# A delta-rule recurrence on Trainium2: prompt chunks of 32 positions in place of 16, and the number of squaring steps set by the chunk

## The chip, the cores and the metric

The kernel runs as one program on one core of a Trainium2 chip. The metric is the device time of one execution in microseconds (us). Before the change the median of three runs is 2739.01 us (2732.66 to 2741.14).

## The reference, cut to what matters

The program is one inference step of a hybrid decoder layer for a prompt of 256 positions and a sample group of 64 positions (8 sequences of 8 positions). The part that matters here is the RWKV-7 group: 16 heads, each with a 64 x 64 state that is carried over the positions:

```python
def step(S, inp):
    r_t, k_t, v_t, kk_t, a_t, w_t = inp
    sa = jnp.einsum('bhij,bhj->bhi', S, -kk_t)
    S = S * w_t[:, :, None, :] + sa[..., None] * (kk_t * a_t)[:, :, None, :] + v_t[..., None] * k_t[:, :, None, :]
    return S, jnp.einsum('bhij,bhj->bhi', S, r_t)
seq = tuple(jnp.moveaxis(z, 1, 0) for z in (r, k, v, kk, a, decay))
S_T, y = lax.scan(step, wkv0.astype(jnp.float32), seq)
```

The prompt starts from a zero state, each sample sequence from its stored state. Both the outputs y and the last states are returned. Everything else of the layer (projections, sparse attention, cross attention, the experts) stays as it is.

## The kernel before, in words

All arithmetic is in float32. The recurrence is computed in chunks: within a chunk, positions act on each other through a strictly triangular matrix A; outside it, a chunk is a linear map of the 64 x 64 state plus an added term. A prompt chunk has 16 positions (`CP`), a sample chunk 8 (`CS`), so there are 16 prompt chunks in a row, and 8 sample chunks that each have a sequence to themselves.

`rwkv_prepare` (L512) makes the decayed keys and queries with a running sum that restarts at each chunk. `rwkv_core` (L706) does the rest. Its work comes in six groups (`GROUPS`): for each half of the heads the sample tile (tile 2), then prompt tile 0, then prompt tile 1. A prompt group has two quads of four heads and 128 positions, a sample group one quad of eight heads and 64 positions: ten quads in all.

A quad does the following, in this order on TensorE: transposes of its operands into token order (L1046), the chunk matrices A and their kin (L1060, L1075), which VectorE masks (L950, L955; L941, L945 for the sample), a product with the values (L1090, `akv`), and then the inverse (I - A)^-1 applied to two right sides at once. That is the loop `for it in range(nit)`: in each round TensorE makes A^(2^it) times xx (L1090), VectorE adds it to xx (L962), and TensorE squares the power twice, once as it is and once transposed (L1090 too), which ScalarE copies out of PSUM (L877). The next round waits for the add and for the copies. `nit` is 4 in every quad: the first two rounds make two squares, the third one, the last none. A round's matmuls are 128 x 128 in a prompt quad; the sample quad does them as two halves of 64 (L1091, L1092).

Then come the maps: `E` = 4 chunk columns for each half of the tile, so 8 chunks per quad. The map matmuls (L1125) are 64 x 64 tiles with 4 x 64 = 256 columns, those of the added term (L1134) as well, twice as many. Their operands are spread over the chunks with a 0/1 mask (`em4`), by GpSimd (L838: `bx`, `vx`) and by VectorE (L969: `wx`, on which L1134 waits). ScalarE copies the maps out (L885), VectorE the added terms (L976). The quad ends with L1164 (the queries' part) and its copies (L982, L984).

The scan over chunks is laid between these stages by hand: while group g is computed, the state steps of group g - 1 run. Each quad has spots 0 to 7 (spot 0 ahead of the rounds, spots 1 to 4 at the end of rounds 0 to 3, spot 5 between maps and added terms, 6 ahead of L1164, 7 after it), and a group has 16 places (8 per prompt quad, two per spot in a sample quad). Step c of a group stands at odd place 2c + 1. One step is 16 small matmuls for the state (L1025), 16 for the output (L1029), and on VectorE two operations ahead of them (L923, L924) and two behind (L930: the new state; L931: the output). A sample group also has, at even places, the export of the last sequence's state (L1037, copied by L855) and the load of the next (L1017, copied by L915). After the last group, the 8 steps of its chunks run alone, then one export (L1037). `rwkv_finish` (L1189) begins when all engines are through.

Of the kernel before, what the change touches and what calls it, by code (L numbers as in the profile page):

```python
# [15 lines left out]
P = 128  # L16
# [6 lines left out]
HD = 64  # L23
# [6 lines left out]
AT = NH * HD  # L30
IDXW = NH ** -0.5 * HD ** -0.5
CH = 512
CP, CS = 16, 8
PAST, PAGE, NPG = 1024, 128, 8
KEYS = PAST + SS
NEG = -1.0e30
# [20 lines left out]
def consts():  # L57

    p = np.arange(P)
    out = {}  # L60
    ident = np.eye(P, dtype=np.float32)
    bones = (p[:, None] // HD == p[None, :] // HD).astype(np.float32)

    def chunk_masks(m, c):
        s, t = np.arange(m)[:, None], np.arange(m)[None, :]
        same = s // c == t // c
        return np.stack([same & (s < t), same & (s <= t)], 1), same & (t < s)

    ab16, lo16 = chunk_masks(128, CP)
    ab8, lo8 = chunk_masks(64, CS)  # L70
    scan = np.ones(TOK)
    scan[0:SP_:CP] = 0
    scan[SP_::CS] = 0
    em4 = p[:, None] // CP % 4 == np.arange(4)[None, :]
    em8 = p[:, None] % SS // CS == np.arange(8)[None, :]
    pad = lambda a: np.concatenate([a.reshape(a.shape[0], -1), np.zeros((P - a.shape[0], a[0].size))], 0)
    cols = [("ident", ident), ("bones", bones), ("ab16", ab16), ("lo16", lo16), ("ab8", np.tile(ab8, (2, 1, 1))), ("lo8", np.tile(lo8, (2, 1))),
            ("scan", np.broadcast_to(scan, (P, TOK))), ("em4", em4), ("em8", em8)]
    where, at, parts = {}, 0, []
    for n, a in cols:  # L80
        a = a.reshape(P, -1).astype(np.float32)
        where[n] = (at, a.shape[1])
        at += a.shape[1]
        parts.append(a)
    out["c_main"] = np.ascontiguousarray(np.concatenate(parts, 1))

    to_head = np.stack([2 * j + p[:, None] // HD == np.arange(NH)[None, :] for j in range(HP)], 1)
    out["c_heads"] = np.ascontiguousarray(np.concatenate([to_head.reshape(P, -1), pad(to_head.transpose(2, 1, 0))], 1).astype(np.float32))


# [615 lines left out]
def rwkv_core(ph, I, O, R):  # L706
# [13 lines left out]
    with ExitStack() as tmp:  # L720
        al = lambda n, s, d=F32: tmp.enter_context(nc.sbuf_tensor(n, s, d))

        sta = al("sta", [P, 4, HD])
        ends = al("ends", [P, HP, 24])
    wf, xf = R["wf"], R["xf"]
    mts, nns, qys = view(wf, 0, 2, 4, 8, HD), view(wf, 4096, 2, 4, 8, HD), view(wf, 8192, 2, 2, 4, P)
    tm, ab, ak, a1 = view(wf, 10240, 2, 4, P), view(wf, 11264, 4, 2, P), view(wf, 12288, 4, 2, P), view(wf, 13312, 4, P)
# [17 lines left out]
    so_turned, so_read = sem("so_turned"), sem("so_read")  # L745
    so_out = [pool_dma_sem(f"so_out{i}") for i in range(2)]
    cch = sem("core_dve_chain")
    nit = 4
    E = 4
    MAPB, ADDB = (2, 3), (4, 5)  # L750
    QYB, CHB = 6, 7
    SQB = [(2, 3), (4, 5), (6,)]
    ident = cw("ident")
    GROUPS = [(hg, ti) for hg in range(2) for ti in (2, 0, 1)]
    NGR = len(GROUPS)
# [11 lines left out]
    def taken(buf, f, ti, i):  # L767
        if ti == 2:
            return buf[:, f // 2 % 2, 2 * (f % 2) + i, :, :].unsqueeze(2)
        return buf[:, f // 2 % 2, 2 * (f % 2):2 * (f % 2) + 2, 4 * i:4 * i + 4, :]  # L770

    def places(ti, q, spot):
        return (2 * spot, 2 * spot + 1) if ti == 2 else (8 * q + spot,)
# [1 line left out]
    def parts(gi, place):  # L775
# [7 lines left out]
        if ti == 2:  # L783
            if odd:
                yield "step", gi - 1, c
            else:
                if c:
                    yield "export", gi - 1, c - 1
                yield "load", gi - 1, c
        elif odd:  # L790
            yield "step", gi - 1, c
        if place == 15 and ti:
            yield "export", gi - 1, c

    with nc.Block() as block:
        @block.sync
        def _(sp):
# [10 lines left out]
        def _(g):  # L808
# [13 lines left out]
            for k, f0, gi, hg, ti, t0, m, q, hp in quads():  # L822
# [3 lines left out]
                if ti == 2:  # L826
# [5 lines left out]
                                ins.then_inc(bv_spread, 1)  # L832
                    send(gi, range(16))
                    continue
                em = cw("em4").unsqueeze(2).to_broadcast([P, E, P])
                for dst, col in ((bx, 1), (vx, 3)):
                    for p_ in range(2):
                        g.tensor_tensor(dst[:, p_, 0:E, :], tm[:, p_, col, :].unsqueeze(1).to_broadcast([P, E, P]), em, ALU.mult).then_inc(bv_spread, 1)  # L838
# [6 lines left out]
        def _(a):  # L845
# [11 lines left out]
            for k, f0, gi, hg, ti, t0, m, q, hp in quads():  # L857
# [11 lines left out]
                    chain(gi, place)  # L869
                a.wait_ge(akv_made, k + 1)  # L870
                a.activation(xx[:, :, HD:P], bank[0][:, 0:4 * HD].rearrange("t (h j) -> t h j", h=4), ACT.Copy).then_inc(x_begun, 1)
                for it in range(nit - 1):
                    for place in places(ti, q, it + 1):
                        chain(gi, place)
                    for half in range(2 if it < nit - 2 else 1):
                        a.wait_ge(sq_made, ns + 1)
                        a.activation(pw[:, it % 2, half, :, 0:m], bank[SQB[it][half]][:, 0:4 * m].rearrange("t (h s) -> t h s", h=4),  # L877
                                     ACT.Copy).then_inc(sq_read, 1)
                        ns += 1
                for place in places(ti, q, 4) + places(ti, q, 5):  # L880
                    chain(gi, place)
                for f in range(f0, f0 + (2 if ti == 2 else 1)):
                    a.wait_ge(map_made, f + 1)
                    for i in range(2):
                        ins = a.activation(taken(mts, f, ti, i), bank[MAPB[i]][:, :].rearrange("p (a b j) -> p a b j", a=(8 if ti == 2 else 2), j=HD), ACT.Copy)  # L885
# [7 lines left out]
        def _(v):  # L893
# [42 lines left out]
            for k, f0, gi, hg, ti, t0, m, q, hp in quads():  # L936
# [20 lines left out]
                for place in places(ti, q, 0):  # L957
                    chain(gi, place)
                v.wait_ge(x_begun, 2 * k + 2)
                for it in range(nit):  # L960
                    v.wait_ge(xm_made, 4 * k + it + 1)
                    v.tensor_tensor(xx[:, :, :], xx[:, :, :], bank[it % 2][:, :].rearrange("t (h x) -> t h x", h=4), ALU.add).then_inc(x_added, 1)  # L962
                    for place in places(ti, q, it + 1):
                        chain(gi, place)
                    v.wait_ge(x_added, 4 * k + it + 1)
                ne = E if ti < 2 else 8
                em = cw("em4" if ti < 2 else "em8").unsqueeze(2).to_broadcast([P, ne, HD])
# [5 lines left out]
                for f in range(f0, f0 + nf):  # L973
                    v.wait_ge(add_made, f + 1)
                    for i in range(2):
                        ins = v.tensor_copy(taken(nns, f, ti, i), bank[ADDB[i]][:, :].rearrange("p (a b j) -> p a b j", a=(8 if ti == 2 else 2), j=HD))  # L976
# [16 lines left out]
        def _(e):  # L993
# [46 lines left out]
            for k, f0, gi, hg, ti, t0, m, q, hp in quads():  # L1040
# [56 lines left out]
                ins.then_inc(akv_made, 1)  # L1097
                e.wait_ge(ab_read, 6 * k + 6)
                e.wait_ge(x_begun, 2 * k + 2)
                for it in range(nit):  # L1100
                    if it:
                        e.wait_ge(x_added, 4 * k + it)
                        e.wait_ge(sq_read, 5 * k + (2, 4, 5)[it - 1])
                    up = (lambda h: ab[:, h, 0, 0:m]) if it == 0 else (lambda h: pw[:, (it - 1) % 2, 0, h, 0:m])
                    lo = (lambda h: a1[:, h, 0:m]) if it == 0 else (lambda h: pw[:, (it - 1) % 2, 1, h, 0:m])
                    for h in range(4):
# [10 lines left out]
                    for place in places(ti, q, it + 1):  # L1117
                        chain(gi, place)
                e.wait_ge(x_added, 4 * k + 4)
                e.wait_ge(bv_spread, 4 * k + 4)  # L1120
                if ti < 2:
                    for p_ in range(2):
                        for h in (2 * p_, 2 * p_ + 1):
                            for r in (0, 1):
                                ins = e.matmul(half(bank[MAPB[r]][:, 4 * HD * p_:4 * HD * (p_ + 1)], h), half(xx[:, h, 0:HD], r),  # L1125
                                               half(bx[:, p_, 0:E, cols(h)], r), start=True, stop=True)
                    ins.then_inc(map_made, 1)
                    chain(gi, 8 * q + 5)
# [1 line left out]
                    for p_ in range(2):  # L1130
                        for i in range(2):
                            for h in (2 * p_, 2 * p_ + 1):
                                for r in (0, 1):
                                    ins = e.matmul(half(bank[ADDB[r]][:, 4 * HD * p_:4 * HD * (p_ + 1)], h), half(tm[:, p_, 1 + i, cols(h)], r),  # L1134
                                                   half((wx[:, h, 0:E, :], vx[:, p_, 0:E, cols(h)])[i], r), start=(i == 0), stop=(i == 1))
                    ins.then_inc(add_made, 1)
                else:
# [1598 lines left out]
```

## Time and profile before

| | us |
|---|---|
| median of three runs | 2739.01 |
| the three runs | 2732.66, 2739.01, 2741.14 |
| profiled execution | 2731.44 |
| its span | 2729.8 |
| TensorE busy in the span | 2492.3 (91%) |
| VectorE / ScalarE / GpSimd busy | 721.3 / 446.8 / 136.4 |
| mean granted TensorE clock | 0.956 of 2.4 GHz |

The span is counted from the first to the last instruction of the profiled execution. In a timeline, each row has a start, a duration, the engine (PE is TensorE, PEld its weight loads, DVE VectorE, ACT ScalarE, POOL GpSimd), the line of the kernel, the operation, what is written and read, the number of instructions in the run, and in brackets how long the engine had been idle and what released it. Rows of one engine with a count are merged; the start-to-start distance of two PE rows is what the first of them cost TensorE. A matrix product in float32 is two MATMUL instructions.

### The profile page before, as it was taken

What the parts mean: (1) busy time and instruction counts of PE and PEld (TensorE: products, weight loads), DVE (VectorE), ACT (ScalarE), POOL (GpSimd) and SP (SyncE); (2) the same over time, 40 slices, a digit from 0 to 9 for tenths busy, and PEclk for the clock granted to TensorE, in tenths of its full rate; (3) what the DMA queues carried; (4) which work ended last, traced back from release to release, by engine and by line L of the source; (5) the groups of instructions that cost most, each with busy time, mean ns of one, the idle gap of its engine ahead of it and who ended that gap; (6) DMA issues with size and microseconds to landing.
All of it is one profiled execution on the core that took longest, in us unless ns stands there. A gap on an engine that the chain in (4) does not pass through costs nothing. (4 is left out here: it accounts for less than half of the span.)

```text
span 2729.8 us, 34745 instructions
## 1 busy us (share of the span) xinstructions
PE 2492.3 (91%) x13968; PEld 1388.3 (51%) x13968; DVE 721.3 (26%) x1328; ACT 446.8 (16%) x881; POOL 136.4 (5%) x180
## 2 busy tenths in 40 slices
PE   7999999999998978887999877999998999899996
PEld 4656765555555757776445545333343443333332
DVE  1044902121212745554301213021111121111112
ACT  2021013323323322221002220000000000000001
POOL 0000003001110022210000000000000000000000
PEclk9999999999998999997999977999999999999998
DMA  5612353777782211011442123999998999999995
GB/s 171 180 62 86 107 162 101 258 258 262 251 281 101 77 32 21 6 27 43 165 179 99 62 90 145 403 409 405 405 404 362 389 405 391 368 381 405 404 420 236
DMA packets 198790, 615.17 MB, mean 225 GB/s; under 512 B 37566, under 2 KB 113149, under 8 KB 147501
## 3 DMA queue, kind: packets, MB, share of 16 engines
q1 hardware_dynamic: 186045, 572.78, 54.8%
q0 software_dynamic: 10272, 35.96, 4.0%
q10 hardware_dynamic: 2320, 4.23, 0.4%
q8 instruction: 116, 1.90, 0.3%
q14 instruction: 37, 0.30, 0.0%
HBM read 600.66 MB, written 15.01 MB: 226 GB/s over the span
## 5 line engine op out<-in xcount | busy, mean ns | idle before, releaser
L360 PE MATMUL bank<-ht,w 128*128 128x320 f32 (+1 forms) x1888 | 565.1, 441 | 3.7 <-PEq L237 2.6
L2582 PE MATMUL bank<-wexp,fr 128*64 128x512 f32 x2048 | 449.6, 597 | 11.9 <-issue 10.4
L360 PEld LDWEIGHTS bank<-ht,w 128*128 128x128 f32 (+1 forms) x1888 | 341.5, 192 | 140.2 <-issue 29.1
L2582 PEld LDWEIGHTS bank<-wexp,fr 128*64 128x64 f32 x2048 | 146.8, 138 | 299.6 <-issue 298.4
L2635 PE MATMUL bank<-wexp,ut 128*64 128x512 f32 x1024 | 223.5, 594 | 11.5 <-ACT ut L2545 11.0
L2500 DVE TENSOR_TENSOR x<-x,bank 128x512 f32<-128x512 f32 x160 | 110.0, 688 | 390.9 <-PE bank L2594 382.9
L2635 PEld LDWEIGHTS bank<-wexp,ut 128*64 128x64 f32 x1024 | 72.0, 137 | 152.7 <-issue 136.5
L2562 PE MATMUL bank<-oh,hn 128*128 128x256 f32 x512 | 129.4, 396 | 8.1 <-DVE oh L2486 6.8
L1183 PE MATMUL bank<-work,fr 128*128 128x512 f32 x256 | 116.2, 613 | 7.0 <-DMA work<-in_w_out 6.0
L2594 PE MATMUL bank<-ys,sg 128*128 128x512 f32 x256 | 115.8, 606 | 2.0 <-ACT sg L2535 2.0
L2562 PEld LDWEIGHTS bank<-oh,hn 128*128 128x128 f32 x512 | 93.1, 192 | 46.3 <-issue 27.3
L1090 PE MATMUL bank<-work 128*128 128x128 f32 (+1 forms) x640 | 84.4, 287 | 17.0 <-DVE work L950 7.7
L1836 ACT ACTIVATE work<-bank 128x512 f32<-128x512 f32 x128 | 75.8, 597 | 103.0 <-PE bank L1777 102.5
L2545 ACT ACTIVATE ut<-bank 128x512 f32<-128x512 f32 x16 | 9.6, 597 | 498.3 <-PE bank L2625 498.3
L1090 PEld LDWEIGHTS bank<-work 128*128 128x128 f32 x640 | 77.7, 199 | 20.5 <-issue 11.3
L1183 PEld LDWEIGHTS bank<-work,fr 128*128 128x128 f32 x256 | 49.7, 197 | 70.4 <-issue 70.4
L2594 PEld LDWEIGHTS bank<-ys,sg 128*128 128x128 f32 x256 | 47.9, 192 | 69.0 <-issue 66.9
L1777 PEld LDWEIGHTS bank<-cm,work 128*128 128x128 f32 x512 | 61.5, 142 | 42.1 <-issue 14.0
L1777 PE MATMUL bank<-cm,work 128*128 128x128 f32 x512 | 79.1, 277 | 0.5 <-ACT work L1836 0.5
L2493 DVE TENSOR_TENSOR fr<-bank,gx 128x512 f32<-128x512 f32 x64 | 41.2, 686 | 135.3 <-PE bank L2565 135.3
L2548 ACT ACTIVATE ys<-bank 128x512 f32<-128x512 f32 x64 | 33.0, 603 | 225.6 <-PE bank L2635 225.6
L2522 DVE TENSOR_TENSOR u<-u,bank 128x512 f32<-128x512 f32 x16 | 11.0, 687 | 221.7 <-PE bank L2582 221.7
(425 smaller groups left out, 2474.3 us busy)
## 6 DMA issues: line engine op xcount, KB each, us to landing
wexp<-in_w_e SPq DMA_DIRECT2D x384, 1024.0 KB, 11.9
w<-in_w_in SPq DMA_DIRECT2D x29, 2048.0 KB, 8.8
work<-in_cache_k SPq DMA_DIRECT2D x64, 512.0 KB, 5.5
x<-in_cache_v POOLq DMA_DIRECT2D x64, 512.0 KB, 5.5
work<-in_w_out SPq DMA_DIRECT2D x4, 2048.0 KB, 19.6
work<-in_w_out SPq DMA_DIRECT2D x2, 4096.0 KB, 13.3
work<-in_w_cq SPq DMA_DIRECT2D x1, 4096.0 KB, 13.6
ckk<-in_cache_mem_k SPq DMA_DIRECT2D x8, 512.0 KB, 7.7
```

Of the source, the lines that this page charges most:

```text
L360: ins = e.matmul(self.bank[self.bank_no[n]][:width, 0:TOK], self.w[:, c % 2, k, j:j + width], self.ht[:, k, :], start=(k == 0), stop=(k == ...
L1090: return e.matmul(out, lhs, rhs, start=True, stop=True)
L1183: return e.matmul(out[:, :], fr[:, k, t0:t0 + m], w, start=start, stop=stop)
L1777: ins = e.transpose(bank[g % 2][:, n * P:(n + 1) * P], kp[:, 4 * i + n, hp * P:(hp + 1) * P], cw("ident"))
L1836: a.activation(ktr[:, g % 8, :], bank[g % 2][:, :], ACT.Copy).then_inc(ktr_read, 1)
L2493: v.tensor_tensor(xg[buf][:, k:k + 3:2, :], bank[GB[i // 2][i % 2]][:, :].rearrange("p (k s) -> p k s", k=2), S["gx"][:, k:k + 3:2].unsque ...
L2500: v.tensor_tensor(xs, xs, bank[SB[i % 4]][:, :], ALU.add).then_inc(sc_read, 1)
L2548: a.activation(ys[:, CH * c:CH * c + CH], bank[2 + c][:, :], ACT.Copy).then_inc(y_read, 1)
L2562: e.matmul(bank[GB[j][i]][:, QS * y:QS * y + QS], hn[:, t, k * P:(k + 1) * P], oh[:, t, :], start=(t == 0), stop=False)
L2582: ins = e.matmul(half(bank[u // 4], a_), xg[buf][:, kk, P * h + SLOTS * a_:P * h + SLOTS * a_ + SLOTS], w[:, u % RING, a_, DE * k:DE * k + ...
L2594: ins = e.matmul(b[:, :], sg[:, t0:t0 + P], ys[:, CH * c:CH * c + CH], start=True, stop=True)
L2635: ins = e.matmul(half(bank[2 + c], a_), ut[:, f, SLOTS * a_:SLOTS * a_ + SLOTS], w[:, u % RING, a_, CH * c:CH * c + CH], start=(f == 0), s ...
```

## The change

Prompt chunks become 32 positions long. Steps of a prompt group fall from 8 to 4, at places 3, 7, 11 and 15; maps and added terms have `E` = 2 chunk columns per half tile, so 128 columns a matmul in place of 256; the operations that spread or copy them halve in width. The rounds become 5 for prompt tiles and 3 for the sample tile (`NIT`); a quad makes 2 x `NIT` - 3 squares, the third pair and the fourth single one into the banks 2 to 5 again. With five rounds, the fifth has no spot of its own; with three, spot 4 follows the rounds. The state of a step moves from column 64 to column 128 of its PSUM bank (`4 * CP`).

```diff
-CP, CS = 16, 8
+CP, CS = 32, 8
-    em4 = p[:, None] // CP % 4 == np.arange(4)[None, :]
+    em2 = p[:, None] // CP % 2 == np.arange(2)[None, :]
-        ends = al("ends", [P, HP, 24])
+        ends = al("ends", [P, HP, SP_ // CP + 8])
-    nit = 4
-    E = 4
+    NIT = (5, 5, 3)
+    E = HD // CP
-    SQB = [(2, 3), (4, 5), (6,)]
+    SQB = [(2, 3), (4, 5), (2, 3), (4, 5)]
+    def counts():
+        xs, sq = [0], [0]
+        for k, f0, gi, hg, ti, t0, m, q, hp in quads():
+            xs.append(xs[-1] + NIT[ti])
+            sq.append(sq[-1] + 2 * NIT[ti] - 3)
+        return xs, sq
 in parts():
-        elif odd:
-            yield "step", gi - 1, c
+        elif odd and c % (CP // 16) == CP // 16 - 1:
+            yield "step", gi - 1, c // (CP // 16)
 on GpSimd (L838), VectorE (L969):
-                em = cw("em4").unsqueeze(2).to_broadcast([P, E, P])
+                em = cw("em2").unsqueeze(2).to_broadcast([P, E, P])
 on ScalarE:
-                for it in range(nit - 1):
-                    for place in places(ti, q, it + 1):
-                        chain(gi, place)
+                nit = NIT[ti]
+                for it in range(nit - 1):
+                    if it < 3:
+                        for place in places(ti, q, it + 1):
+                            chain(gi, place)
                     for half in range(2 if it < nit - 2 else 1):
                         a.wait_ge(sq_made, ns + 1)
...
-                for place in places(ti, q, 4) + places(ti, q, 5):
-                    chain(gi, place)
+                for spot in range(min(nit, 4), 6):
+                    for place in places(ti, q, spot):
+                        chain(gi, place)
 on TensorE (VectorE's loop alike):
                 for it in range(nit):
                     if it:
-                        e.wait_ge(x_added, 4 * k + it)
-                        e.wait_ge(sq_read, 5 * k + (2, 4, 5)[it - 1])
+                        e.wait_ge(x_added, x_at[k] + it)
+                        e.wait_ge(sq_read, sq_at[k] + min(2 * it, 2 * nit - 3))
...
-                    for place in places(ti, q, it + 1):
+                    if it < 4:
+                        for place in places(ti, q, it + 1):
+                            chain(gi, place)
+                for spot in range(nit + 1, 5):
+                    for place in places(ti, q, spot):
                         chain(gi, place)
-                                ins = e.matmul(half(bank[MAPB[r]][:, 4 * HD * p_:4 * HD * (p_ + 1)], h), half(xx[:, h, 0:HD], r),
+                                ins = e.matmul(half(bank[MAPB[r]][:, E * HD * p_:E * HD * (p_ + 1)], h), half(xx[:, h, 0:HD], r),
                                                half(bx[:, p_, 0:E, cols(h)], r), start=True, stop=True)
```

## Rows read from the trace of the kernel before

**Rows 1.** Busy time by stretch: from:to, length, busy us of each engine, clock, DMA.
```profile
994.80:1056.40 61.60, 50.74 (x692) 44.16 (x689) 33.08 (x79) 15.58 (x29) 13.01 (x15) 1.00 0.17 34
1056.40:1108.50 52.10, 44.93 (x625) 40.70 (x624) 28.35 (x66) 12.38 (x23) 8.76 (x9) 0.97 0.02 4
...
1258.40:1288.30 29.90, 15.05 (x264) 13.87 (x260) 11.64 (x36) 0.59 (x1) 0.73 (x1) 0.56 0.03 5
```
**Rows 2.** Timeline of a quad of prompt tile 1, from round 0 to L1164.
```profile
1062.87 2.92 PE L1090 MATMUL bank<-work 128*128 128x128 f32 x24 [0.56 <-ACT work L871]
...
1065.72 0.68 PE L1025 MATMUL bank<-sta,work 64*64 64x64 f32 x16
1065.83 0.60 ACT L877 ACTIVATE work<-bank 128x512 f32<-128x512 f32 x1 [0.30 <-PE bank L1090]
...
1066.76 2.94 PE L1090 MATMUL bank<-work 128*128 128x128 f32 x24
...
1070.48 2.02 PE L1090 MATMUL bank<-work 128*128 128x128 f32 x16 [0.78 <-ACT work L877]
...
1072.43 0.68 PE L1025 MATMUL bank<-sta,work 64*64 64x64 f32 x16
...
1073.47 1.16 PE L1090 MATMUL bank<-work 128*128 128x128 f32 x8
...
1075.49 1.43 DVE L969 TENSOR_TENSOR x<-work,cm 128x256 f32<-128x256 f32 x4
...
1075.51 1.09 PE L1125 MATMUL bank<-x,work 64*64 64x256 f32 x16 [0.88 <-DVE work L962]
...
1077.22 0.43 PE L1134 MATMUL bank<-x,work 64*64 64x256 f32 x2
...
1079.19 1.53 PE L1164 MATMUL bank<-work 128*64 128x128 f32 x24
```
**Rows 3.** Timeline of VectorE: copies of 128 and 64 columns.
```profile
965.53 0.28 DVE L896 COPY ends<-t 128x128 f32<-128x128 f32 x1 [6.42 <-PEq L237]
965.71 0.22 DVE L897 COPY ends<-t 128x64 f32<-128x64 f32 x1
```
**Rows 4.** Timeline of a quad of prompt tile 0, from round 2 to L1134.
```profile
1010.30 2.02 PE L1090 MATMUL bank<-work 128*128 128x128 f32 x16 [0.42 <-ACT work L877]
...
1013.29 1.16 PE L1090 MATMUL bank<-work 128*128 128x128 f32 x8
...
1014.92 0.59 ACT L855 ACTIVATE t<-bank 64x512 f32<-64x512 f32 x1 [1.96 <-PE bank L1037]
1015.76 0.43 PE L1017 MATMUL bank<-cm,t 64*128 64x64 f32 x4 [0.88 <-ACT t L855]
...
1016.13 1.09 PE L1125 MATMUL bank<-x,work 64*64 64x256 f32 x16
...
1018.25 1.96 PE L1134 MATMUL bank<-x,work 64*64 64x256 f32 x32
```
**Rows 5.** Timeline of TensorE, first sample quad: the beginnings of rounds 0 and 1.
```profile
972.91 0.29 PE L1091 MATMUL bank<-work 64*64 64x128 f32 x1 [0.58 <-ACT work L871]
...
975.50 0.29 PE L1091 MATMUL bank<-work 64*64 64x128 f32 x1 [0.57 <-ACT work L877]
```
**Rows 6.** Timeline of TensorE in the steps after the last group.
```profile
1259.87 0.68 PE L1025 MATMUL bank<-sta,work 64*64 64x64 f32 x16 [1.40 <-DVE t L931]
...
1261.74 0.70 PE L1025 MATMUL bank<-sta,work 64*64 64x64 f32 x16 [0.77 <-DVE sta L930]
...
1269.31 1.12 PE L1025 MATMUL bank<-sta,work 64*64 64x64 f32 x16 [0.76 <-DVE sta L930]
...
1271.96 1.12 PE L1025 MATMUL bank<-sta,work 64*64 64x64 f32 x16 [0.77 <-DVE sta L930]
```
**Rows 7.** Round 0 of another quad of tile 1 on TensorE's timeline.
```profile
1088.19 4.54 PE L1090 MATMUL bank<-work 128*128 128x128 f32 x24 [0.56 <-ACT work L871]
```
**Rows 8.** Busy time by stretch, as in rows 1, around that round.
```profile
1088.00:1090.00 2.00, 1.81 (x8) 1.84 (x9) 0.00 (x0) 0.04 (x1) 0.00 (x0) 0.55 0.00 0
```

More of the change, by code:

```diff
@@ L77, in consts @@
     cols = [("ident", ident), ("bones", bones), ("ab16", ab16), ("lo16", lo16), ("ab8", np.tile(ab8, (2, 1, 1))), ("lo8", np.tile(lo8, (2, 1))),
-            ("scan", np.broadcast_to(scan, (P, TOK))), ("em4", em4), ("em8", em8)]
+            ("scan", np.broadcast_to(scan, (P, TOK))), ("em2", em2), ("em8", em8)]
     where, at, parts = {}, 0, []
@@ L769, in taken @@
             return buf[:, f // 2 % 2, 2 * (f % 2) + i, :, :].unsqueeze(2)
-        return buf[:, f // 2 % 2, 2 * (f % 2):2 * (f % 2) + 2, 4 * i:4 * i + 4, :]
+        return buf[:, f // 2 % 2, 2 * (f % 2):2 * (f % 2) + 2, E * i:E * i + E, :]
+    def counts():
[4 more added lines that the diff above has]
+        return xs, sq
     def places(ti, q, spot):
@@ L789, in parts @@
                 yield "load", gi - 1, c
-        elif odd:
-            yield "step", gi - 1, c
+        elif odd and c % (CP // 16) == CP // 16 - 1:
+            yield "step", gi - 1, c // (CP // 16)
         if place == 15 and ti:
             yield "export", gi - 1, c
+    x_at, sq_at = counts()
     with nc.Block() as block:
@@ L884, in _ @@
                     for i in range(2):
-                        ins = a.activation(taken(mts, f, ti, i), bank[MAPB[i]][:, :].rearrange("p (a b j) -> p a b j", a=(8 if ti == 2 else 2), j=HD), ACT.Copy)
+                        ins = a.activation(taken(mts, f, ti, i), bank[MAPB[i]][:, 0:(8 if ti == 2 else 2 * E) * HD].rearrange("p (a b j) -> p a b j", a=(8 if ti == 2 else 2), j=HD), ACT.Copy)
                     ins.then_inc(map_read, 1)
@@ L959, in _ @@
                 v.wait_ge(x_begun, 2 * k + 2)
+                nit = NIT[ti]
                 for it in range(nit):
-                    v.wait_ge(xm_made, 4 * k + it + 1)
+                    v.wait_ge(xm_made, x_at[k] + it + 1)
                     v.tensor_tensor(xx[:, :, :], xx[:, :, :], bank[it % 2][:, :].rearrange("t (h x) -> t h x", h=4), ALU.add).then_inc(x_added, 1)
-                    for place in places(ti, q, it + 1):
+                    if it < 4:
+                        for place in places(ti, q, it + 1):
+                            chain(gi, place)
+                    v.wait_ge(x_added, x_at[k] + it + 1)
+                for spot in range(nit + 1, 5):
+                    for place in places(ti, q, spot):
                         chain(gi, place)
-                    v.wait_ge(x_added, 4 * k + it + 1)
                 ne = E if ti < 2 else 8
-                em = cw("em4" if ti < 2 else "em8").unsqueeze(2).to_broadcast([P, ne, HD])
+                em = cw("em2" if ti < 2 else "em8").unsqueeze(2).to_broadcast([P, ne, HD])
                 for h in range(4):
@@ L975, in _ @@
                     for i in range(2):
-                        ins = v.tensor_copy(taken(nns, f, ti, i), bank[ADDB[i]][:, :].rearrange("p (a b j) -> p a b j", a=(8 if ti == 2 else 2), j=HD))
+                        ins = v.tensor_copy(taken(nns, f, ti, i), bank[ADDB[i]][:, 0:(8 if ti == 2 else 2 * E) * HD].rearrange("p (a b j) -> p a b j", a=(8 if ti == 2 else 2), j=HD))
                     ins.then_inc(add_read, 1)
@@ L1099, in _ @@
                 e.wait_ge(x_begun, 2 * k + 2)
+                nit = NIT[ti]
                 for it in range(nit):
                     if it:
-                        e.wait_ge(x_added, 4 * k + it)
-                        e.wait_ge(sq_read, 5 * k + (2, 4, 5)[it - 1])
+                        e.wait_ge(x_added, x_at[k] + it)
+                        e.wait_ge(sq_read, sq_at[k] + min(2 * it, 2 * nit - 3))
                     up = (lambda h: ab[:, h, 0, 0:m]) if it == 0 else (lambda h: pw[:, (it - 1) % 2, 0, h, 0:m])
@@ L1116, in _ @@
                         ins.then_inc(sq_made, 1)
-                    for place in places(ti, q, it + 1):
+                    if it < 4:
+                        for place in places(ti, q, it + 1):
+                            chain(gi, place)
+                for spot in range(nit + 1, 5):
+                    for place in places(ti, q, spot):
                         chain(gi, place)
-                e.wait_ge(x_added, 4 * k + 4)
+                e.wait_ge(x_added, x_at[k + 1])
                 e.wait_ge(bv_spread, 4 * k + 4)
@@ L1133, in _ @@
                                 for r in (0, 1):
-                                    ins = e.matmul(half(bank[ADDB[r]][:, 4 * HD * p_:4 * HD * (p_ + 1)], h), half(tm[:, p_, 1 + i, cols(h)], r),
+                                    ins = e.matmul(half(bank[ADDB[r]][:, E * HD * p_:E * HD * (p_ + 1)], h), half(tm[:, p_, 1 + i, cols(h)], r),
                                                    half((wx[:, h, 0:E, :], vx[:, p_, 0:E, cols(h)])[i], r), start=(i == 0), stop=(i == 1))
```

## The prediction

> **What bounds the kernel now.** I read the busy time by stretch first, to place the stage, then the timeline of one quad of each kind, row by row, and last the steps behind the last group. In the prompt groups TensorE is busy for 50.7 of 61.6 us (tile 0) and 44.9 of 52.1 us (tile 1), while VectorE, the next, has 33.1 and 28.4 [rows 1]. So TensorE's program is the path, with its waits: each product of a round waits for the round before. In the quad of tile 1 the reader is to see the period of a round. Round 1 begins at 1066.76 and round 2 at 1070.48, 3.72 us later: 24 matmuls of 128 x 128 for 2.94 us and 0.78 us of waiting for ScalarE's copy of the second square [rows 2]. The state steps, on the other hand, lie in such waits: behind round 0 the step takes from 1065.72 to 1066.76, but ScalarE's copy runs from 1065.83 to 1066.43 in any case, and with the 0.14 us from such a copy's end to the next matmul round 1 could not begin before 1066.57. A step there costs 0.19 us of its 1.04 [rows 2]. Only behind the last group do steps run alone: 29.9 us at a granted clock of 0.56, of which eight steps take most [rows 1].
>
> **The sum, part by part**, all on TensorE's time, as start-to-start distances.
>
> *Quads of tile 1 (four).* Before [rows 2], from the start of round 0 to that of L1164: round 0 with its step 3.89, round 1 3.72, round 2 (one square, and a step) 2.99, round 3 2.04, maps with a step 1.71, added terms 1.97: together 16.32. Afterwards steps stand only at spots 3 and 7. Rounds 0 and 1 have two squares and no step: 3.72 each. Round 2 has two squares and the step: 3.89. Round 3 makes one square: 16 matmuls take 1.95 (1070.48 to 1072.43), then ScalarE's 0.11 to its start, 0.60 for the copy and 0.14 to the next matmul: 2.80. Round 4 is the old round 3: 2.04. The maps have half the columns; L1134 then waits for VectorE's four spread operations of 128 x 128, of which a copy of that size takes 0.28 [rows 3]; three at a pace of 0.21 and a last one at 0.28 are 0.91, with the wake-up 0.95. The added terms take half, 1.0. That is 18.12, so +1.80 a quad, +7.2 in all.
>
> *Quads of tile 0 (four).* Beside them run the sample steps, whose count does not change: each quad keeps four steps, four loads and four exports. Before [rows 4]: round 2 2.99 (1010.30 to 1013.29), round 3 with export and load 2.84 (to 1016.13), maps with a step 2.12 (to 1018.25). Afterwards round 2 is 3.89. Round 3 has 16 matmuls (1.95), then ScalarE copies the square (0.11 + 0.60) and only behind it the exported state (0.59 [rows 4]); the load waits for that copy (0.25) and takes 0.37 (1015.76 to 1016.13): 3.85. Round 4 is 2.04; maps 0.5 and a step 1.04: 1.55. So 7.95 becomes 11.33, and the narrower L1134 gives 0.97 back: +2.4 a quad, +9.6 in all.
>
> *Sample quads (two).* One round with two squares goes: 975.50 - 972.91 = 2.59 [rows 5]. In the first, with nothing beside it, -2.6. In the second four of its eight steps go too. One ahead of L1164 is full path (-1.0); those behind VectorE's masks and adds lie beside waits, for which I take -0.5 together: -4.1. Its bounds are -2.6 (all steps hidden) and -6.8 (four steps of 1.04 on the path).
>
> *Steps behind the last group.* Four of eight go. The first took 1.87 (1259.87 to 1261.74), those at the low clock 2.65 (1269.31 to 1271.96) [rows 6]. The ones that stay are the first four, so the four that go are low-clock ones: -10.6. The output of a step is twice as wide: L931 goes from 64 to 128 columns, 0.22 to 0.28 [rows 3], and the next step waits for it: +0.3 over four. L1029 gets 32 columns for 16; L1025 with 64 columns has the same pace, so nothing. -10.3, at least -7.2 if all went at the pace of the first.
>
> *Nothing for the rest.* GpSimd's spreading halves, but ended long before its use. ScalarE's and VectorE's narrower copies of maps and terms lie beside L1134 and L1164; were they on the path they would shorten it, by no more than 0.3 a quad. In `rwkv_prepare` only the grouping of the same elements changes. No DMA is added or moved, and no queue: exports and loads keep their order. The stages behind begin when the core is through, so a shift passes on as it is.
>
> The sum: +7.2 + 9.6 - 2.6 - 4.1 - 10.3 = -0.2 us. Against the profiled execution's own 2731.44 (its span of 2729.8 and 1.6 around it) this is 2731.2. That execution is 7.6 below the median of the three runs, which is forecast: 2738.8.
>
> **Bounds of what the trace does not show.** No row has a 64 x 64 tile with 128 columns. From below: L1025, with 64, has 16 in 0.46 to 0.52 (1065.72 to the L1029 behind it, half of the step's 1.04) and L1125, with 256, has 16 in 0.91 (1075.51 to the step) [rows 2]. At the wide end L1134 gains nothing, +0.97 in each of eight quads, and if VectorE's spreading gained nothing either another +0.5: +11.8 in all; at the narrow end it is as I took it, within 0.1. I take the narrow end, as half the columns of L1125 is 0.46, no less than what L1025 shows to be possible. The Trainium skill ("TensorE: Matmul & The Clock Gate", back-to-back issue gap) names a floor of about 62 ns per matmul where the sequencer decodes in software; L1134 would then keep 32 x 62 ns = 2.0 us, an estimate from that page, and the sum would rise by 7.8. The rows speak against it: L1025's matmuls begin 29 to 32 ns apart.
>
> The second unknown is the granted clock. Round 0 at 1088.19 took 4.54 us in place of 2.92, at a granted 0.55, the 1.2 GHz level [rows 2, 7, 8]: 1.6 us, after a quad's head in which TensorE waits for VectorE's masks. It happens in two of the eight prompt quads, and once more at the end of the second sample quad. The heads don't change, but before them the new kernel has more idle time between the last round and L1134. Bounds: all three vanish, -4.7; six more, +9.6. I take no change.
>
> **The rivals.**
>
> *The clock falls more often* (slower). TensorE is less busy around the maps: a step of 1.04 us and half the columns go, waits of 0.9 and 0.45 stay. If that makes the clock fall at six more of the sixteen heads and map stretches, 6 x 1.6 = 9.6: 2748.4, and it decides from six on. For it: the two falls that are there stand at such waits. Against it: quads of tile 0 have such waits too, and their stretch holds a clock of 1.00 [rows 1]; a round more of dense matmuls stands in each quad. The Trainium skill ("TensorE: Matmul & The Clock Gate", the part on the clock gate) has activity release the throttle, and idle time bring it back; [rows 7, 8] agree in kind, how often it would strike here no run shows. Chance 0.13.
>
> *The narrow matmuls gain nothing* (slower): +7.8 to +11.8, so 2747 to 2751. L1025's pace speaks against it. Chance 0.05.
>
> *The falls of the clock vanish and the steps were worth more* (faster): -4.7, the second sample quad at its bound (-2.7 more), and a step hidden in rounds 0 and 1 worth 0.3 more in each of eight quads (-2.4) make -10: 2729. It needs all three. Chance 0.13.
>
> *The change doesn't reach the path*: a round more that fits into a wait. Round 1 follows round 0 by data, and TensorE fills 2.94 of 3.72 us, so I see no such wait; it would give 8 x 3.7 = 30 us less, 2709, and gets 0.01.
>
> **How the numbers follow.** The forecast, within a few us of no change, has 0.68; it is 2738.8, its own range 2732 to 2745. With the runs' own spread of 8.5 us (2732.66 to 2741.14) and the two bounds above, 8 in 10 lie between 2728 and 2750. About 0.3%, 8.2 us, is what a measurement of this kernel can tell from no change. Faster by more: 0.13 + 0.01, slower by more: 0.13 + 0.05; the rest, 0.68, is the same.
>
> **What would show it right or wrong.** In the profile after: rounds 1 to 3 of a tile 1 quad about 3.72, 3.89 and 2.80 long; 0.95 from L1125 to L1134 and 1.0 from L1134 to L1164; a stretch of tile 1 of 55.7 us for 52.1, of tile 0 of 66.4 for 61.6; the second sample group 4 us shorter; the stretch behind the last group 19.6 for 29.9 us. Wrong would be the forecast if the step behind round 2 delays round 3 by more than its 0.17, if L1134 stays near 2 us, or if low-clock rounds of 4.5 us stand in most quads.

## The result, and the profile after

The changed kernel takes 2714.78 us (median of 5, 2711.19 to 2724.95) against 2741.14 before (5 runs): ratio 0.9917, 95% interval 0.9895 to 0.9938. By the ratio it is faster by 23 us, where I had forecast no change, and it lies outside my range. The profiled execution took 2713.8 us, span 2712.1, 17.7 less than that of before. I split the span at TensorE's first recurrent matmul, at the first matmul of the finish (L1256, before L1235), at the first gather of the experts (L2583, before L2562) and at their last wait of 2.00 us on the last scatter:

```
                      to core   core   finish..route   experts   rest
before                 965.5    322.8      390.0       1020.0    31.5
after                  967.8    318.0      387.2       1007.5    31.6
difference              +2.3     -4.8       -2.8        -12.4    +0.1
```

Most of the gain lies in a stage that the change doesn't touch. In the core the single steps came out nearly as worked out. A quad of tile 1 on the timeline after (answers to [rows 2]; start, length, engine, line; idle time ahead in brackets):

```profile
1072.47 2.92 PE L1106 MATMUL bank<-work 128*128 128x128 f32 x24 [0.78 <-ACT work L887]
...
1076.17 2.92 PE L1106 MATMUL bank<-work 128*128 128x128 f32 x24 [0.78 <-ACT work L887]
...
1079.01 0.68 PE L1041 MATMUL bank<-sta,work 64*64 64x64 f32 x16
...
1080.07 2.05 PE L1106 MATMUL bank<-work 128*128 128x128 f32 x16
...
1082.90 1.13 PE L1106 MATMUL bank<-work 128*128 128x128 f32 x8 [0.78 <-ACT work L887]
...
1084.86 0.90 DVE L985 TENSOR_TENSOR x<-work,cm 128x128 f32<-128x128 f32 x4
...
1084.88 0.67 PE L1146 MATMUL bank<-x,work 64*64 64x128 f32 x16 [0.85 <-DVE work L974]
...
1085.81 1.10 PE L1155 MATMUL bank<-x,work 64*64 64x128 f32 x32 [0.27 <-DVE x L985]
...
1086.84 1.42 PE L1185 MATMUL bank<-work 128*64 128x128 f32 x22
```

Round 1 to round 2 is 3.70 us (forecast 3.72), round 2 with its step 3.90 (3.89), round 3 2.83 (2.80), round 4 1.98 (2.04), the maps 0.93 (0.95), the added terms 1.03 (1.0). The stretches of tile 0, of tile 1 and behind the last group (busy time by stretch, answers to [rows 1]):

```profile
994.60:1062.30 67.70, 55.29 (x738) 50.19 (x737) 32.30 (x80) 16.90 (x33) 9.65 (x15) 0.97 0.16 31
1062.30:1116.30 54.00, 43.25 (x546) 39.08 (x544) 22.56 (x52) 13.92 (x27) 5.35 (x9) 1.00 0.02 4
1266.40:1285.80 19.40, 7.26 (x138) 6.30 (x135) 6.79 (x20) 0.59 (x1) 0.73 (x1) 0.63 0.04 8
```

67.7 us (forecast 66.4), 54.0 (55.7), 19.4 (19.6). The two misses are the clock: now the stretch of tile 0 holds a fall (0.97, before 1.00) and that of tile 1 none (1.00, before 0.97). Behind the last group four steps stand (answers to [rows 6]):

```profile
1268.01 0.68 PE L1041 MATMUL bank<-sta,work 64*64 64x64 f32 x16 [1.45 <-DVE t L942]
1269.96 0.68 PE L1041 MATMUL bank<-sta,work 64*64 64x64 f32 x16 [0.83 <-DVE sta L941]
1271.91 1.12 PE L1041 MATMUL bank<-sta,work 64*64 64x64 f32 x16 [0.83 <-DVE sta L941]
1274.66 1.12 PE L1041 MATMUL bank<-sta,work 64*64 64x64 f32 x16 [0.83 <-DVE sta L941]
```

Now the experts. TensorE's program runs eight steps there, the first and the last written out and six in a loop of three turns of two, so it jumps back twice. TensorE's timeline behind the two jumps, before (not among the rows ahead of the prediction: I hadn't looked):

```profile
2071.53 0.61 PE L2572 MATMUL bank<-cm,og 128*128 128x128 f32 x3 [1.94 <-issue]
2077.39 1.12 PE L2582 MATMUL bank<-wexp,fr 128*64 128x512 f32 x2 [5.25 <-issue]
...
2331.03 0.61 PE L2572 MATMUL bank<-cm,og 128*128 128x128 f32 x3 [1.83 <-issue]
2336.80 1.98 PE L2582 MATMUL bank<-wexp,fr 128*64 128x512 f32 x4 [5.16 <-issue]
```

and after:

```profile
2066.64 0.61 PE L2593 MATMUL bank<-cm,og 128*128 128x128 f32 x3 [1.94 <-issue]
2067.18 1.08 PE L2603 MATMUL bank<-wexp,fr 128*64 128x512 f32 x4
...
2319.19 0.73 PE L2593 MATMUL bank<-cm,og 128*128 128x128 f32 x3 [2.21 <-issue]
2319.86 2.83 PE L2603 MATMUL bank<-wexp,fr 128*64 128x512 f32 x6
```

"Issue" is idle time in which TensorE waited for nothing that the profile shows. Before, three gate transposes run after the jump and then TensorE stands for 5.2 us; after, it goes straight on. Behind such a stall the clock is low. The busy time by stretch, before, behind the first jump and for the whole stage, columns as in [rows 1]:

```profile
2072.00:2076.00 4.00, 0.14 (x1) 0.00 (x1) 1.92 (x2) 0.44 (x1) 0.00 (x0) 0.83 1.03 420
2076.00:2080.00 4.00, 2.61 (x6) 0.77 (x8) 0.00 (x0) 0.00 (x0) 0.00 (x0) 0.50 1.00 414
...
1678.40:2698.40 1020.00, 987.89 (x4313) 394.84 (x4313) 169.71 (x245) 57.87 (x113) 0.00 (x0) 0.99 0.93 383
```

and the stage after:

```profile
1673.00:2680.60 1007.60, 985.85 (x4313) 394.66 (x4313) 169.73 (x245) 57.64 (x112) 0.00 (x0) 1.00 0.94 388
```

The same 4313 matmuls, 2.0 us less busy, 10.4 less idle: that is the two stalls. Weights were not what was missing: among TensorE's waits in the whole stage before (us in total, times, longest), the one for weights is 0.5 us.

```profile
PE bank L2582 <- issue: 10.4, 2, 5.2
...
PE bank L2635 <- DMA wexp<-in_w_e: 0.5, 1, 0.5
```

### The profile page after: what moved, and what is told of

Same layout as the page of the kernel before. It is cut to its first block and busy times, and to the rows that moved or that the text cites. A ratio compares the mean times of both kernels' runs of the same rounds, so it can differ in the third digit from the quotient of the medians.

```text
span 2712.1 us, 33839 instructions
## 1 busy us (share of the span) xinstructions
PE 2475.7 (91%) x13552; PEld 1377.0 (51%) x13552; DVE 694.7 (26%) x1270; ACT 451.1 (17%) x893; POOL 122.1 (5%) x180
## 5 line engine op out<-in xcount | busy, mean ns | idle before, releaser
L2583 PE MATMUL bank<-oh,hn 128*128 128x256 f32 x512 | 129.4, 396 | 8.2 <-DVE oh L2507 6.8
L1106 PE MATMUL bank<-work 128*128 128x128 f32 (+1 forms) x832 | 106.1, 282 | 23.2 <-ACT work L887 11.0
L2583 PEld LDWEIGHTS bank<-oh,hn 128*128 128x128 f32 x512 | 93.1, 192 | 46.6 <-issue 27.6
L1106 PEld LDWEIGHTS bank<-work 128*128 128x128 f32 x832 | 98.1, 194 | 28.2 <-issue 15.0
```

The source lines that it names most:

```text
L1106: return e.matmul(out, lhs, rhs, start=True, stop=True)
L2583: e.matmul(bank[GB[j][i]][:, QS * y:QS * y + QS], hn[:, t, k * P:(k + 1) * P], oh[:, t, :], start=(t == 0), stop=False)
```

## The experiments

What the change does to the experts is to shorten TensorE's program ahead of them: 13552 matmuls for 13968 by the page, 842 instructions less in the compiled program (a matmul with its weight load is two). So the head of the expert loop, instruction 21017 before, is 20175 after: modulo 256 at place 25 before, at 207 after. Theory A: that place decides how much code is at hand after a jump back. Rival B: the new recurrence makes the experts faster through data or transfers. Rival C: chance.

**The place of the loop head.** Small matmuls put ahead of the first expert step move the head and leave the steps as they are. In the kernel before there are 182 instructions, in the changed one 74, 54 or 88:

```diff
             e.sem_inc(w_used, RING)
+            for _ in range(45):
+                e.matmul(bank[2][0:32, 0:8], cw("ident")[0:32, 0:32], cw("ident")[0:32, 0:8], start=True, stop=True)
+            e.transpose(bank[2][0:32, 0:32], cw("ident")[0:32, 0:32], cw("ident")[0:32, 0:32])
             quads(e, number_of_rounds(e), step)
```

> The kernel before, with 182 instructions of small matmuls put into TensorE's stream ahead of the expert stage's first step, where TensorE idles 6.76 us for the one-hots. They only move the head of the expert loop within TensorE's code, to the place that it has in the changed kernel, counted modulo 256 instructions (207 instead of 25). Theory A (where the loop head lies decides what a jump back costs): the two stalls of 5.25 and 5.16 us behind the three gate transposes go, with the stretches of about 6.8 us at the lower clock behind them; the expert stage takes about 1008 us instead of 1020, the kernel 2727 to 2731 against 2741. The core keeps its 322.8 us. Rival B (the experts ran faster for what the new recurrence leaves behind, data or the transfers' timing): the stage stays at 1020 and the time within 3 us of before. Rival C (the two profiles differed by chance): stalls come or go without regard to the place.

Kernel before with the head at 207: 2723.19 us, ratio to before 0.9955 (0.9943 to 0.9967), experts 1006.4 us. Its timeline behind the jumps has lost both stalls:

```profile
2084.55 0.61 PE L2572 MATMUL bank<-cm,og 128*128 128x128 f32 x3 [2.20 <-issue]
2085.09 1.08 PE L2582 MATMUL bank<-wexp,fr 128*64 128x512 f32 x4
...
2337.16 0.61 PE L2572 MATMUL bank<-cm,og 128*128 128x128 f32 x3 [2.27 <-issue]
2337.70 2.79 PE L2582 MATMUL bank<-wexp,fr 128*64 128x512 f32 x12
```

> The changed kernel with 74 such instructions at the same spot, which put the head of the expert loop back where the kernel before has it modulo 256 instructions (25). Theory A: both stalls of about 5.2 us are back behind the three gate transposes, the expert stage takes about 1020 us instead of 1007.5, the kernel 2724 to 2728: still 14 to 17 under before, from the core and the stages behind it. Rival B: no stall, 2714 to 2716. Rival C: no regard to the place.

Changed kernel with the head at 25: 2729.12 us, ratio to before 0.9981 (0.9971 to 0.9991), experts 1020.7 us, and the stalls are back:

```profile
2068.83 0.96 PE L2593 MATMUL bank<-cm,og 128*128 128x128 f32 x3 [2.34 <-issue]
2074.71 1.97 PE L2603 MATMUL bank<-wexp,fr 128*64 128x512 f32 x4 [4.93 <-issue]
...
2328.78 0.61 PE L2593 MATMUL bank<-cm,og 128*128 128x128 f32 x3 [2.25 <-issue]
2334.32 1.98 PE L2603 MATMUL bank<-wexp,fr 128*64 128x512 f32 x4 [4.93 <-issue]
```

A holds both ways, and B and C fall. (In the second run the head is instruction 20249, in the kernel before 21017: 768 apart, three times 256, with the same stalls.) The two effects add up: 0.9955 x 0.9981 = 0.9936, and the changed kernel as it is gave 0.9917 (0.9895 to 0.9938), 0.9932 and 0.9947 (below). The first run lies under its 2727 to 2731 and the second above its 2724 to 2728, only 5.9 under before and not 14 to 17: both ranges counted from 2741, and before took 2735.05 in this set. In the first, the added matmuls cost 3.2 us (4.88 us of idle time and 5.10 of matmuls ahead of the gather, for 6.76 of idle time), so the place alone is worth somewhat more than its ratio says. The 74 instructions of the second cost 0.1 us.

> One look at the stalls: the changed kernel with the loop head at place 5 modulo 256 (54 instructions of small matmuls ahead). At place 25 the second stall comes behind the 10 instructions of the gate transposes, which puts the end of a block of 256 at place 35, and TensorE goes on 7.8 to 8.2 us after its last matmul before the jump. From place 5 there are 30 instructions to that end, three transposes and 11 matmuls: 2.0 + 0.6 + 11 x 0.22 = 5.0 us, so if blocks of 256 with one end at 35 are what counts, a second stall of 2.8 to 3.2 us stands behind the 11th matmul of the first expert unit's line. If only place 25 as such is bad, no second stall; if the head's nearness to some other point counts, another length or another spot.

```profile
2065.64 0.96 PE L2593 MATMUL bank<-cm,og 128*128 128x128 f32 x3 [2.20 <-issue]
2066.53 4.00 PE L2603 MATMUL bank<-wexp,fr 128*64 128x512 f32 x10
2071.20 1.08 PE L2603 MATMUL bank<-wexp,fr 128*64 128x512 f32 x4 [0.67 <-issue]
```

The spot is right and the size is not. The second stall stands behind ten matmuls of the expert's line: with the 10 instructions ahead of them that is 30, the end at place 35 (I had said eleven, having left out two instructions that are no matmuls). It is 0.67 and 0.80 us, not 2.8 to 3.2, because the ten ran for most of their time at the low clock (granted 0.69 from 2066.50 to 2070.50), 4.00 us and not 2.2. What stays the same is the time from the last matmul before the jump to the first one beyond place 35: 7.80 and 7.60 us before, 8.22 and 7.79 in the changed kernel at place 25, 7.76 and 8.00 here (2071.20 - 2065.64 + 2.20). The code behind the block's end comes at that time, whatever has run meanwhile. Experts: 1013.2 us (one execution, 2716.76 us in all).

> The same look with the head at place 39 (88 instructions ahead), just behind the end that place 25 points to: a whole block of some 250 instructions is there after the first stall, so theory A with the end at 35 expects the first stall of about 2 us alone, as at place 207. If the end lay a few instructions further on than I think, or if any head near an end is bad, a second stall of 5 to 6 us is there as at 25.

```profile
2081.92 0.61 PE L2593 MATMUL bank<-cm,og 128*128 128x128 f32 x3 [1.84 <-issue]
2082.46 1.94 PE L2603 MATMUL bank<-wexp,fr 128*64 128x512 f32 x8
```

As A expects, the first stall alone; experts 1005.0 us (one execution, 2725.43 us in all, with a core of 324.3 us and six falls of the clock). So place 25 is bad because it is close ahead of an end, and 39, behind it, is good.

The traces also hold the fetches themselves, as packets of the instruction queue. The page of the kernel before lists them (packets, MB, share):

```profile
q8 instruction: 116, 1.90, 0.3%
```

Each is of 16384 bytes, and those at the jumps take 1.0 to 1.1 us. At all 22 jumps of the eleven profiles that have the loop, one of them starts 0.3 to 0.9 us before the last matmul ahead of the jump ends, and the first transpose comes 1.52 to 1.63 us after it has landed. The next packet starts only 5.6 to 6.1 us after the first. At the six jumps with a second stall TensorE goes on 1.37 to 1.54 us after that one has landed: in the kernel before the packets start at 2068.89 and 2074.89, the second lands at 2075.97, and TensorE goes on at 2077.39. So both stalls are waits for code, the first one too. Why the second packet starts so late no run shows; where the loop is written out, packets are 21 to 35 us apart through the stage and TensorE never stands for one.

The Trainium skill ("Runtime: NRT & Kernel Launch", instruction fetch mechanics) says that instructions come in blocks of 256, are fetched ahead only in sequence, and that a jump to a target that is not at hand waits for a fetch. The trace agrees, with a stall of 1.74 to 2.34 us at each of the 22 jumps; that the block behind the target's is late as well, by 7.6 to 8.2 us after the jump, only these runs show.

**No jump.** TensorE's loop written out:

```diff
-            quads(e, number_of_rounds(e), step)
+            with e.Fori(0, number_of_rounds(e)) as r:
+                for q in range(QUADS):
+                    step(r, q, q % 2, q == 0, q == QUADS - 1)
```

> The changed kernel with TensorE's expert loop written out (eight steps behind each other, no jump back inside a round; 4442 instructions more). Theory A (a jump back is paid for in code that has to come first): the remaining stalls of 1.94 and 2.21 us at 2066.6 and 2319.2 go, with the lower clock behind the second; the experts take 1000 to 1004 us for 1007.5, the kernel 2707 to 2711. Rival: the stall is the loop's own register work, or code that runs straight on comes late as well: then as many or more stalls of 1 to 5 us over the stage, and 2714 or above.

> The changed kernel with TensorE's expert loop written out, once more and now on one chip with the changed kernel beside it. Its profile had the expert stage 8 us shorter (1002.2 us) and no stall at a jump, but its six times went from 2708 to 2722. If the stage's gain holds and the scatter is that of the clock's falls: the median 5 to 9 us under the changed kernel's. If writing out costs elsewhere what it saves: within 3 us of it.

> The changed kernel as it is, the other half of that comparison: 2712 to 2719, stalls of about 2 us at the two jumps back, one to three falls of the clock in the core.

No stall is left where the jump was:

```profile
2062.57 3.60 PE L2656 MATMUL bank<-wexp,ut 128*64 128x512 f32 x16
2066.11 0.64 PE L2593 MATMUL bank<-cm,og 128*128 128x128 f32 x3
2066.68 2.79 PE L2603 MATMUL bank<-wexp,fr 128*64 128x512 f32 x12
```

and the experts take 1002.2 and 1002.1 us, against 1007.5, 1007.7 and 1005.3 in the changed kernel's three profiles (code that runs straight on is not late here). In the whole time it can't be told: 2716.64 (0.9931, 0.9915 to 0.9947) and 2717.42 (0.9935, 0.9912 to 0.9958), beside 2721.17 of the changed kernel (0.9947, 0.9928 to 0.9965). My 2707 to 2711 was missed by the median, and the 5 to 9 us of the second run too; its times go from 2706.9 to 2731.3. The changed kernel beside it missed its own 2712 to 2719 too, and has six falls in the core, not one to three. Where this scatter comes from the third profile of the changed kernel shows, below.

**The recurrence's parts.** Chunks of 16 (the first two edits) with four rounds in the prompt quads (the third edit) or with five; and chunks of 32 with four (the third edit alone). The sample tile has three rounds throughout.

```diff
-    CP, CS = 32, 8
+    CP, CS = 16, 8
-    em2 = p[:, None] // CP % 2 == np.arange(2)[None, :]
+    em2 = p[:, None] // CP % (HD // CP) == np.arange(HD // CP)[None, :]
-    NIT = (5, 5, 3)
+    NIT = (4, 4, 3)
```

> The rounds of squaring alone: chunks of 16 as before, four rounds for the prompt, three for the sample tile, and the loop head at place 207 (120 small-matmul instructions more), so that the experts run as in the changed kernel. It is held against the first run here (recurrence of before, head at 207). The two sample groups should be worth 2.5 and 4.1 to 4.6 us: the core 315.5 to 317 us, with the falls of the clock of before, and 2720 to 2724 in all. If the change's gain in the core came from chunks of 32 and not from the sample tile's rounds, the core would stay above 321.

2718.57 us, 0.9939 (0.9921 to 0.9956), core 324.3. In the median it is 4.6 under the run with the old rounds, of which 1.9 is its shorter row of added matmuls; and my core of 315.5 to 317 was wrong, for two reasons. The first sample group is 2.7 us shorter, as expected. But the second keeps its eight steps here, so the 4.1 to 4.6 that I had for it, four steps among them, could not come: its round alone is worth some 0.7 us (the three rows of that group in the next section). And six falls of the clock stand in this core, against three and four in the two profiles of the old one. The core above 321 is therefore no sign for the chunks of 32.

> The changed kernel as it is, on the chip of the three runs beside it, so that they are held against it. Theory A: one or two stalls of about 2 us at the jumps back and none of 5; 2712 to 2718.

> The changed kernel without the fifth round of squaring in the prompt quads (which leaves the far half of each chunk of 32 incomplete), loop head at place 207 as in the changed kernel. It is the price of the round: in the trace after it takes 3.69 to 3.90 us in a quad of either tile. If all of it lies on the path: 8 x 3.7 = 30 us, core 288, 2684 to 2688. If what prepares the next group on VectorE and ScalarE ends last without it, at most half of that: core 303 or more. For the falls of the clock: if the fifth round's matmuls are what keeps them away, three or more are back in the core (some 1.6 us each); if it is the halved number of steps, they stay away.

> The other cell: chunks of 16 (all 16 steps of a group) with five rounds in the prompt quads (the fifth adds nothing but zeros there) and three in the sample quads. If the round is all on the path here too: core 324 + 8 x 3.7 = 354, 2746 to 2752. Held against the changed kernel it prices chunks of 32 by themselves: about -36 us in the core, for which my sum has 8 x -1.9 (tile 1: 3.72 + 3.89 + ... less 1.80 per quad) and -10.3 behind the last group. If the round hides beside the 16 steps, the core stays under 340. Falls of the clock: fewer than the six of the run with four rounds if the round keeps them away.

The changed kernel: 2716.97 (0.9932, 0.9919 to 0.9945), core 320.4, two falls. Without the fifth round: 2695.09 (0.9853, 0.9838 to 0.9869), core 297.8, so 22.6 less and not 30. Five falls are back, four of them in round 0 of the four quads of tile 0. That round without the fifth, and the same round in the changed kernel:

```profile
1003.86 4.54 PE L1106 MATMUL bank<-work 128*128 128x128 f32 x24 [0.56 <-ACT work L879]
```

```profile
1005.46 2.92 PE L1106 MATMUL bank<-work 128*128 128x128 f32 x24 [0.56 <-ACT work L879]
```

Against rounds and copies at the full clock the five cost 7.9 us, the two 2.9, so 5.0 of the missing 7.4 us are the clock. From the product with the values to the maps a quad of tile 1 is 14.1 us for 17.8, the whole 3.7 (in the first quad of a half 0.5 less); one of tile 0 is 18.1 for 20.4, of which the fall hides 1.6, so 3.9 without it. Its maps and added terms are 0.6 longer: that is all that the sample steps, exports and loads take back there. With chunks of 16 and five rounds: 2755.08 (1.0069, 1.0052 to 1.0085; above my 2746 to 2752), core 355.5, 31.2 over four rounds (8 x 3.9), and seven falls. So the round doesn't hide beside 16 steps, and neither it nor the wide chunks alone keep the falls away. Against the changed kernel beside it, chunks of 32 by themselves are worth 35.1 us in the core: some 13 in the prompt quads, 4 in the second sample group, 11 behind the last group, and most of the rest in falls.

> A candidate: chunks of 16 with four rounds for the prompt and three for the sample tile, and TensorE's expert loop written out. By the sum of the prediction this core is 6.5 us shorter than the changed one (the sample groups' gain without the 16.8 dearer and 10.3 cheaper of the prompt): 2702 to 2706. By the profiles so far, in which chunks of 16 go with three to six falls of the clock and chunks of 32 with one, it is 3 to 6 us longer: 2714 to 2718, and the changed recurrence with the loop written out (2716.6 in the first set) stays the faster.

2714.15 us (0.9921, 0.9906 to 0.9935), core 324.5, experts 1001.3: level with the changed kernel on the same chip (2716.97), as the profiles said and not as my sum did. Nothing tried that computes the whole is clearly faster than the changed kernel.

## Why the prediction was wrong

**The step that failed** is "Nothing for the rest": "The stages behind begin when the core is through, so a shift passes on as it is". The experts became 12.4 us shorter, with the same instructions. Two stalls of 5.25 and 5.16 us, which stood in the trace of before for anyone who listed TensorE's idle times by cause, depend on where the loop head lies in the program, and a change that removes 416 matmuls ahead of it moves the head. I had priced the matmuls that go and not asked what their going moves. With the head put back to its place the changed kernel takes 2729.12 us, 0.9981 (0.9971 to 0.9991) of before, 2.5 to 7.9 us less: within my bound of no change, and inside my range.

**The sum in the core was right in most of its terms.** The distances in the quad of tile 1 agree to within 0.1 us, those in tile 0 to within 0.3; a quad that no fall touches became 1.75 us longer in tile 1 (1.8 forecast) and 2.25 in tile 0 (2.4). The first sample group gave -2.5 for -2.6, the steps behind the last group -10.5 for -10.3. The narrow L1155 ran at the pace that I took: 1.03 us, 32 ns per matmul, so the 2.0 us at 62 ns did not come. The eight prompt quads cost 12.9 us, not 16.8: 3.0 of the missing 4 are the clock (three falls of 4.7 us together before, of which the third cost 1.4 us in the head of the quad behind the second sample quad, and one of 1.6 after), the rest is the smaller price of a quad.

The second sample group's -4.6 for -4.1 was luck. From L1164 to the next group's first transpose it takes, before, with chunks of 16 and the shorter rounds, and after the change (columns as in [rows 1]):

```profile
1106.10:1143.20 37.10, 33.81 (x688) 25.99 (x686) 26.78 (x57) 6.08 (x13) 8.77 (x8) 0.99 0.01 2
```

```profile
1126.60:1163.00 36.40, 31.83 (x638) 24.06 (x637) 26.08 (x56) 5.31 (x11) 8.77 (x8) 1.00 0.01 2
```

```profile
1113.90:1146.30 32.40, 28.03 (x512) 20.22 (x509) 18.56 (x40) 5.32 (x11) 8.46 (x8) 1.00 0.01 2
```

I had given the round 2.6 us and the four steps 1.5. With eight steps beside it the round is worth 0.7, where the first sample group, with nothing beside it, gave 2.5; the four steps are worth 4.0, nearly their full 1.04 each.

**"I take no change" for the clock** is the second miss, a small one. Between the profiled executions three falls of some 1.6 us became one; without the clock the core would be 1.6 us shorter, not 4.8. But this is no fixed property of the kernel: the core of before and the changed one, by stretch (columns as in [rows 1]),

```profile
965.50:1288.30 322.80, 264.46 (x3880) 225.60 (x3880) 168.51 (x390) 69.38 (x132) 61.78 (x66) 0.94 0.08 16
```

```profile
967.80:1285.80 318.00, 251.61 (x3464) 216.46 (x3465) 141.99 (x332) 73.33 (x144) 47.93 (x66) 0.97 0.08 16
```

and the same changed kernel in its third profile:

```profile
973.30:1297.50 324.20, 258.08 (x3465) 222.70 (x3465) 141.92 (x332) 73.33 (x144) 48.02 (x66) 0.95 0.08 15
```

318.0 us at a granted 0.97 and 324.2 at 0.95, with one fall and with six, for one program. The stages from finish to route go with it, 387.2 and 392.6 us, so two executions of one kernel are 11.6 us apart there, and that third set's times do lie in two groups, 2714.9 to 2716.6 and 2725.8 to 2726.6. The -4.8 and -2.8 us of the first table are therefore within what the changed kernel differs from itself. Over many executions a difference stays: with the head at 25 in both, the mean granted clock was 0.952 to 0.958 in 17 executions of the kernel before and 0.957 to 0.960 in 12 of the changed one. Part of that is the low-clock steps that went; that the rest is fewer falls is likely but not shown, as one execution of each was profiled. What decides between the two patterns stays open.

**The rivals.** Falls more often (slower): in three of the eight profiles of the changed recurrence, with six, six and seven falls in the core, against three and four in the old one's two. Narrow matmuls gain nothing: refuted by the rows. Falls vanish and steps worth more, 2729: one or two falls are left in the other five profiles, and the steps of the second sample group were worth more, but not by what it needs. A round that fits into a wait, 2709: its time is nearest to the measured one, its mechanism is refuted, since the round costs 3.7 us in a quad of tile 1 and 3.9 in one of tile 0, less the 0.6 that maps and added terms give back there. No rival had the mechanism that moved the time.

## What to carry to other kernels

Before a change is priced, list the idle times of the bounding engine that wait for nothing, over the whole span and not in the changed stage alone: they can belong to the program's code, as here, and an edit ahead of them can then move them by more than the edit is worth. When a stage that was not touched changes its time, compare its instruction count and its "issue" gaps first, look at when the instruction queue's packets land, then move the loop head with small instructions to see whether the time follows. Compare parts of two profiles only after the falls of the clock in each have been counted: here they hid 1.6 us of a round's 3.9. A loop head close ahead of a block's end is the bad place; just behind one costs nothing more than the jump.

## What was not expected of the hardware

- A jump back on TensorE costs 1.74 to 2.34 us (22 jumps, eleven profiles), and the code beyond the head's own block of 256 instructions comes 7.6 to 8.2 us after it (six jumps, three kernels), because the next packet of 16384 bytes starts only 5.6 to 6.1 us after the first. What is left of the block decides the further stall: 4.9 to 5.3 us with 10 instructions, 0.7 to 0.8 with 30, none with 84 or with some 250. The stage of 1005 to 1008 us is then 1020.
- The low clock behind the first stall shortens the second: at place 5 the ten matmuls took 4.00 us for 2.2, all of it hidden in the wait for code.
- The changed recurrence has cores of 318.0 to 328.3 us in different executions (eight profiles, with stages behind that differ), in step with a granted clock of 0.97 to 0.93.
